# Stick-breaking attention weights: from key tiles with softplus sums on TensorE to whole rows with sigmoids and a scan on VectorE

## The chip, the cores and the metric

The kernel runs on the 8 NeuronCores of one Trainium2 chip. Every core runs the same program on its own 128 rows of the sequence, and no core waits for another. The metric is the device time of the slowest core, in microseconds.

## The reference, cut to what matters

One layer of a hybrid encoder with 1024 tokens and a model width of 1024, in float32. After a norm and one wide projection there are two attention branches, a gated merge with `w_out`, and a gated MLP with a short convolution. The change touches the second branch only, stick-breaking attention with 8 heads of 64:

```python
z = jnp.einsum('bqhd,bkhd->bhqk', qb, kb).astype(jnp.float32) * scale
causal = kpos[None, :] < qpos[:, None]
log_beta = jax.nn.log_sigmoid(z)
log_keep = jnp.where(causal, jax.nn.log_sigmoid(-z), 0.0)
after = lax.cumsum(log_keep, axis=3, reverse=True) - log_keep
w = jnp.where(causal, jnp.exp(log_beta + after), 0.0)
outs.append(jnp.einsum('bhqk,bkhd->bqhd', w, vb.astype(jnp.float32)))
```

So the weight of key s for query t is sigmoid(z[t,s]) times the product of (1 - sigmoid(z[t,j])) over the keys j between s and t.

## The kernel before, in words

**Work per core.** Each core owns 128 queries and 2 halo queries ahead of them, which the convolution needs (Q = 130 columns). The tokens are rotated so that a core's own rows are the last of 1024 keys. Each core computes the keys and values of all 1024 tokens for itself. Most products are split: a float32 matrix is written as a high part in fp32r and a low part (the rest), and three products (high-high, high-low, low-high) stand for one. ScalarE makes the high part by a copy, VectorE the low part by a subtraction.

**Weights.** 120 blocks of 128 x 1024 float32 come from memory on SP's queue, in the order of `SLOTS`, into a ring of 4 buffers (RA); 12 more (RBW) are used from the last V product on. A load into a buffer waits until the block before in that buffer has been split or multiplied (`w_load`, `raw_free`). Blocks of kind K and V are split (`hi` on ScalarE, `lo` on VectorE); Q, gate, `diff_out`, `sb_out` and `out` are multiplied as they are.

**Order.** `steps` is one list written out in Python. Each engine walks it and issues what it has to do for each step, so the order on every engine is that of the list, and semaphores tie the engines. `project(n, fill)` places the products of block n in parts (4 for K, 8 for the second half of a stick-breaking V, 1 for Q, gate and `diff_out`); behind each part come the evacuations of the groups finished before (`ev`), then one entry of `fill`, then, behind part 0, low parts of weights to come. Their high parts stand ahead of the first part. Groups of products take PSUM banks in turn: four banks at first, three (0, 1, 2) from K block 2 of the stick-breaking branch on.

**The stages** are: sums of squares and keys, values and queries of the differential branch; its attention, beside the products of stick-breaking K 0, K 1 and V 0 (100 to 180 us); stick-breaking Q, K 2, K 3 and V 1 (180 to 256 us); gates and `diff_out` (256 to 307 us); then `sb_out`, `out`, the MLP and the last norm.

**Stick-breaking attention before.** Keys lie on the partitions. There are 4 pairs of heads and 8 tiles of 128 keys, from the last to the first: 32 tiles of 128 keys x 260 columns (two heads x 130 queries). Step `("sb", s)` holds pieces of several tiles in a pipeline. For one tile: TensorE makes the scores z with 3 products against QB, a zero-padded query matrix (L1570); ScalarE copies them scaled (L834), or VectorE adds the mask in the last two key tiles (L1137); VectorE takes the absolute value (L1143), ScalarE exp and ln (L839, L849), VectorE the softplus (L1158) and its two parts (L1163, L1165). TensorE adds sums over later keys: 2 products with the triangular matrix `suffix` (L1537), and 2 with `prefix` for all tiles but the first of a pair (L1528). VectorE subtracts (L1150), ScalarE takes exp twice (L843, L845), GpSimd the low part (L1311), and TensorE multiplies with the values, 2 products (L1551). `y_of` adds the four quarters of a pair's result (L1118 to L1123). The 38 steps are spread over the parts from K block 2 to the twelfth gate.

**Other places the text speaks of.** `subln` is the norm behind the differential attention (L1519 and around). `zero_q` clears QB. `("ev", g)` of a stick-breaking K is a copy on ScalarE (L757) and a subtraction on VectorE (L1017); those of the differential branch have a scaling by the row norm ahead of them (L1015). `sigmoid` (L855) is that of the gates.

## Time and profile before

| what | value |
|---|---|
| median of 3 runs | 445.38 us (445.0 to 445.99) |
| the profiled execution | 446.5 us |
| its span on the slowest core (core 5) | 444.5 us |
| spans of the 8 cores | 443.3, 440.6, 443.1, 440.7, 441.0, 444.5, 442.3, 441.6 us |
| mean granted clock of TensorE, cores 0 to 7 | 0.997, 0.997, 0.998, 0.997, 0.997, 0.990, 0.997, 0.990 |
| busy on core 5: TensorE, VectorE, ScalarE, GpSimd | 430.2, 273.5, 220.9, 38.2 us |

The profiled execution's time is that of the whole launch; the span is from the first to the last instruction of one core. Busy time of an engine is the time in which it has at least one instruction under way. Times in the rows are microseconds from the start of the trace, on core 5 where no other is named; a granted clock of 1.00 is full speed.

### The profile page before, as it was taken

Reading aid. Unit: us, or ns where it says so; the run is one execution under the profiler, and the core shown is the slowest. Engines: PE = TensorE matmul, PEld = TensorE weight load, DVE = VectorE, ACT = ScalarE, POOL = GpSimd, SP = SyncE. Lnnn points to the kernel's source line nnn. Section 1 sums busy time; section 2 is a strip of 40 time slices with the busy share of each in tenths; the row PEclk is TensorE's granted clock in tenths of the full one; section 3 lists DMA queues with packets and bytes.
Section 4 is the critical chain, followed back from the end, with each engine's and each line's share of the span. In section 5 each row is a group of like instructions: output and inputs, shape, how many; then the busy total and the mean of one; then the engine's idle time right before and its main releaser. Section 6 shows DMA issues by size and latency. Waiting matters only on the chain.

```text
span 444.5 us, 7774 instructions; the slowest of 8 cores (440.6 to 444.5 us)
## 1 busy us (share of the span) xinstructions
PE 430.2 (97%) x2974; PEld 389.1 (88%) x2974; DVE 273.5 (62%) x597; ACT 220.9 (50%) x444; POOL 38.2 (9%) x58
## 2 busy tenths in 40 slices
PE   8899999999999999999999989999999999999992
PEld 7689997799977899887999989999999988889981
DVE  2695724574134543355887987864475887787773
ACT  4873422323233231255665665552386766666654
POOL 1005000100000010002222222230000000000001
PEclk9999999999999999999999999999999999999996
DMA  7993040232101100202140089997999999999401
GB/s 187 315 284 118 1 129 14 96 114 76 49 0 49 47 2 1 94 1 95 49 144 1 1 264 306 342 357 220 285 326 319 284 323 331 333 324 323 166 1 47
DMA packets 21477, 71.34 MB, mean 161 GB/s; under 512 B 2424, under 2 KB 3868, under 8 KB 21440
## 3 DMA queue, kind: packets, MB, share of 16 engines
q1 hardware_dynamic: 21152, 70.32, 49.0%
q8 instruction: 24, 0.39, 0.4%
q10 hardware_dynamic: 288, 0.52, 0.3%
q14 instruction: 13, 0.11, 0.1%
HBM read 70.31 MB, written 0.52 MB: 159 GB/s over the span
## 4 chain that ended last, share of the span: by engine, by line
PE 88%; DVE 4%; DMA 4%; ACT 2%; issue 1%; SPq 0%; POOLq 0%; POOL 0%; ACTq 0%; DVEq 0%
PE PS L1394 13%; PE PS L1380 10%; PE PS L1413 10%; PE PS L1439 9%; PE PS L1620 8%; PE PS L1640 7%; PE PS L1677 5%; PE PS L1351 4%; PE PS L1599 3%; PE PS L1481 3%; DMA XT<-in_xt 3%; PE PS L1570 2%; PE PS L1551 2%; PE PS L1584 2%; PE PS L1512 2%; PE PS L1428 2%
## 5 line engine op out<-in xcount | busy, mean ns | idle before, releaser
L1394 PE MATMUL PS<-HT,WA 128*128 128x512 f32 x288 | 70.6, 397 | 0.0
L1394 PEld LDWEIGHTS PS<-HT,WA 128*128 128x128 f32 x288 | 52.9, 188 | 12.8 <-issue 0.7
L1380 PE MATMUL PS<-WA,HT 128*128 128x256 f32 x384 | 47.9, 282 | 0.0
L1413 PE MATMUL PS<-WA,HT 128*128 128x256 f32 x384 | 47.4, 283 | 0.0
L1413 PEld LDWEIGHTS PS<-WA,HT 128*128 128x128 f32 x384 | 46.0, 188 | 0.9 <-issue 0.8
L1380 PEld LDWEIGHTS PS<-WA,HT 128*128 128x128 f32 x384 | 46.4, 188 | 0.5 <-issue 0.4
L1620 PEld LDWEIGHTS PS<-H,RBW 128*128 128x128 f32 x288 | 34.9, 190 | 1.4
L714 ACT ACTIVATE WA<-RA 128x1024 fp32r<-128x1024 f32 x23 | 24.2, 1050 | 23.2 <-DMA RA<-in_weights 12.9
L1620 PE MATMUL PS<-H,RBW 128*128 128x130 f32 x288 | 35.2, 275 | 0.0
L1311 POOL TENSOR_TENSOR WX<-WF,WX 128x260 fp32r<-128x260 f32 x32 | 25.1, 785 | 109.4 <-ACT WF L845 109.4
L943 DVE TENSOR_TENSOR WA<-RA,WA 128x1024 fp32r<-128x1024 f32 x23 | 28.0, 1219 | 4.3 <-ACT WA L714 4.1
L1439 PE MATMUL PS<-HQ,RA 128*128 128x130 f32 x256 | 30.6, 274 | 0.0
L1439 PEld LDWEIGHTS PS<-HQ,RA 128*128 128x128 f32 x256 | 29.7, 190 | 0.1
L1061 DVE CUSTOM_DVE_ANT_1 PS<-PS,packed 128x768 f32<-128x768 f32 (+1 forms) x10 | 9.6, 965 | 31.1 <-PE PS L1481 17.0
L790 ACT ACTIVATE PR<-PS,nmax 128x1024 f32<-128x1024 f32 (+1 forms) x10 | 11.2, 1115 | 32.5 <-DVE nmax L1064 26.9
L1351 PE MATMUL PS<-HT,WA 128*128 128x512 f32 x96 | 23.8, 401 | 2.2 <-DVE HT L927 1.2
L1351 PEld LDWEIGHTS PS<-HT,WA 128*128 128x128 f32 x96 | 17.5, 187 | 8.2 <-DVE HT L927 2.0
L1640 PE MATMUL PS<-WA,HX 128*128 128x512 f32 (+1 forms) x90 | 22.4, 390 | 0.0
L834 ACT ACTIVATE ZC<-PS,rr 128x260 f32<-128x260 f32 x24 | 11.4, 476 | 21.2 <-PE PS L1570 14.0
L943 DVE TENSOR_TENSOR WA<-RBW,WA 128x1024 fp32r<-128x1024 f32 x18 | 21.9, 1216 | 0.0
L1150 DVE TENSOR_TENSOR WF<-ZC,PS 128x260 f32<-128x260 f32 x32 | 13.5, 421 | 11.5 <-PE PS L1537 11.5
L1677 PE MATMUL PS<-WA,GH 128*128 128x512 f32 x78 | 20.3, 400 | 0.0
(175 smaller groups left out, 787.2 us busy)
## 6 DMA issues: line engine op xcount, KB each, us to landing
RBW<-in_weights SPq DMA_DIRECT2D x72, 512.0 KB, 8.3
RA<-in_weights SPq DMA_DIRECT2D x48, 512.0 KB, 6.4
XT<-in_xt SPq DMA_DIRECT2D x7, 512.0 KB, 12.3
RA<-in_weights SPq DMA_DIRECT2D x4, 256.0 KB, 9.1
XO<-in_xt SPq DMA_DIRECT2D x1, 520.0 KB, 13.6
BT<-in_rel_win SPq DMA_DIRECT2D x1, 512.0 KB
GF<-in_norm_final_g SPq DMA_DIRECT2D x1, 512.0 KB, 8.0
XT<-in_xt ACTq DMA_DIRECT2D x1, 256.0 KB, 3.2
```

The source lines that it names most:

```text
L714: act.activation(pair(n)[:, 0, :], raw(n), ACT.Copy).then_inc(w_hi, 1)
L943: dve.tensor_tensor(pair(n)[:, 1, :], raw(n), pair(n)[:, 0, :].bitcast(f32), ALU.subtract).then_inc(w_lo, 1)
L1150: dve.tensor_tensor(WF[:, s % 3, :], ZC[:, s % 4, :], bank(6, 2 * Q), ALU.subtract).then_inc(b_ar, 1)
L1311: pool.tensor_tensor(WX[:, x % 3, 1, :], WF[:, x % 3, :], WX[:, x % 3, 0, :].bitcast(f32), ALU.subtract).then_inc(b_wl, 1)
L1351: last = pe.matmul(bank(groups[2 * n + c][4]), w[:, i, k, :], HT[:, j, k, c * 512:(c + 1) * 512], start=k == 0 and i == j, stop=k == KT - ...
L1380: last = pe.matmul(PS[:, groups[g][4], part % 2 * 256:(part % 2 + 1) * 256], HT[:, j, 4 * kh + k, part * P:(part + 1) * P], w[:, i, k, :], ...
L1394: last = pe.matmul(bank(groups[g][4]), w[:, i, k, :], HT[:, j, k, c * 512:(c + 1) * 512], start=k == 0 and i == j, stop=k == KT - 1 and i ...
L1413: last = pe.matmul(PS[:, groups[g][4], x * 256:(x + 1) * 256], HT[:, j, 4 * kh + k, kt * P:(kt + 1) * P], w[:, i, k, :], start=kh == 0 and ...
L1439: last = pe.matmul(bank(groups[g][4], Q), w[:, k, :], HQ[:, k, :], start=k == 0, stop=k == KT - 1)
L1620: last = pe.matmul(bank(2 * (f % 2), Q), w[:, k, :], H2[:, k, :], start=k == 0, stop=k == KT - 1)
L1640: last = pe.matmul(bank(2 * (g % 2) + 1, width), HX[:, a, k, :], w[:, b, x, :], start=k == 0 and a == b, stop=k == KT - 1 and a == 1)
L1677: last = pe.matmul(bank(4 + c), GH[:, f % 4, a, :], w[:, b, c * 512:(c + 1) * 512], start=f == 0 and a == b, stop=f == NF - 1 and a == 1)
```

## The change

The stick-breaking weights are computed with queries on the partitions, a whole row of 1024 keys at a time. There are 10 items: for each half of the heads (u = 0, 1) one of the two halo queries of four heads (36 rows), and four of one head each (128 rows). For an item:

- `z`: TensorE makes scores into PSUM, 3 products per 512 keys, for both heads of a pair at once from 64 partitions each (four times), or for the halo queries from the zero-padded QZ (twice); VectorE adds the mask over the last 256 keys in place.
- `sig`: ScalarE writes sigmoid(-z) to KEEP and sigmoid(z) to BETA, 1024 wide each, two buffers each.
- `scan`: VectorE runs `tensor_tensor_scan` over KEEP from the last key to the first, then multiplies BETA by KEEP shifted by one.
- `wt`: TensorE transposes the weights in 8 products; ScalarE copies 512 columns twice (high part), VectorE subtracts twice (low part), GpSimd copies in the two halo columns.
- `wav`: TensorE multiplies values and weights in 8 products of 260 columns; `y` adds the quarters as before, with one bank for all heads.

The places of these steps are written out by name, one entry for each part of the products. Q block 1 now comes ahead of K block 2. The K blocks get the row norm's scaling on VectorE, all four of them. The key tiles' steps, the triangles, QB and `zero_q` go. QD and QZ are used again for the stick-breaking queries. The sigmoid's function table is loaded in `subln`. The packed constants grow from 380 to 632 columns.

```diff
     k_blocks("s", 0, 2)
     v_halves("s", 0)
     one("Q", "s", 0)
+    one("Q", "s", 1)
     k_blocks("s", 2, 3)
-    one("Q", "s", 1)
+    one("Q", "s", 2)
     k_blocks("s", 3, 4)
-    one("Q", "s", 2)
     one("Q", "s", 3)
...
+        project_to(at["K", "s"][2], [[("subln",)]])
...
+        project_to(FIRST_HELD + 2, [many(*x.split()) for x in (
+            "z0 sig0", "scan0 sub_y0 sub_y1", "z1 sig1 sub_y2 sub_y3", "scan1", "wt0 sig2", "scan2", "wt1", "",
+            "wav0 wt2", "y0", "wav1 z2 sig3", "y1 scan3 sig4", "scan4", "wt3", "z3 sig5", "wav2 wt4 scan5", "y2",
+            "wav3 z4 sig6", "y3 wt5 scan6 sig7", "scan7", "", "wt6", "", "", "wav4 wt7", "y4", "", "wav5 z5 sig8",
+            "y5 scan8 sig9", "scan9", "", "wt8", "", "wav6 wt9", "y6")])
...
-        stream(("ev", late.pop()))
-        stream(("ev", NG - 3))
+        stream(("ev", late.pop()), ("wav", 2 * NPAIR - 1))
+        stream(("ev", NG - 3), ("y", 2 * NPAIR - 1))
...
+                    act.preload_act_table_set("sigmoid_and_others")
+
+                def sig(x):
+                    rows, g, _, b = sb_item(x)
+                    z = two_banks(b)[0:rows, :]
+                    act.wait_ge(b_m, g + 1)
+                    if x >= 2:
+                        act.wait_ge(b_w, x - 1)
+                        act.wait_ge(b_tr, 2 * (x - 1))
+                    act.activation(KEEP[0:rows, x % 2, 0:S], z, ACT.Sigmoid, scale=-1.0).then_inc(b_kp, 1)
+                    act.activation(BETA[0:rows, x % 2, :], z, ACT.Sigmoid).then_inc(b_be, 1)
+
+                def wt(x):
...
+                    if h:
+                        act.wait_ge(b_av, h)
...
+                    for c in range(2):
+                        act.wait_ge(b_tr, 2 * x + c + 1)
+                        act.activation(WX[:, 4 * c:4 * c + 4, 0, HALO:Q],
+                                       bank(b + c).rearrange("p (k q) -> p k q", k=4), ACT.Copy).then_inc(b_wh, 1)
...
-                        if fam == "d":
-
-                            if g == 0:
-                                dve.wait_ge(s_rb, 1)
-                            dve.tensor_tensor(bank(b), bank(b), RB[:, at], ALU.mult).then_inc(p_sc, 1)
+                        if g == 0:
+                            dve.wait_ge(s_rb, 1)
+                        dve.tensor_tensor(bank(b), bank(b), RB[:, at], ALU.mult).then_inc(p_sc, 1)
...
+                def z(g):
+                    dve.wait_ge(b_z, g + 1)
+                    if g % 3 == 0:
+                        at = PS[0:HROWS, 5, 512 - WIN:512]
+                        dve.tensor_tensor(at, at, sb_mask_h, ALU.add).then_inc(b_m, 1)
+                        return
+                    at = PS[:, 4:8, :].rearrange("p (r c) s -> p r c s", c=2)[:, :, 1, 512 - WIN:512]
+                    m = sb_mask.rearrange("p (r s) -> p r s", r=1).to_broadcast((P, 2, WIN))
+                    dve.tensor_tensor(at, at, m, ALU.add).then_inc(b_m, 1)
+
+                def scan(x):
+                    rows = sb_item(x)[0]
+                    dve.wait_ge(b_kp, x + 1)
+                    keep = KEEP[0:rows, x % 2, 0:S][:, ::-1]
+                    dve.tensor_tensor_scan(keep, keep, ones[0:rows, 0:1].to_broadcast((rows, S)), 1.0,
+                                           ALU.mult, ALU.mult).then_inc(b_sc, 1)
+                    dve.wait_ge(s_z, 1)
+                    dve.wait_ge(b_sc, x + 1)
+                    dve.wait_ge(b_be, x + 1)
+                    dve.tensor_tensor(BETA[0:rows, x % 2, :], BETA[0:rows, x % 2, :], KEEP[0:rows, x % 2, 1:S + 1],
+                                      ALU.mult).then_inc(b_w, 1)
+
+                def wt(x):
...
+                    for c in range(2):
+                        dve.wait_ge(b_wh, 2 * h + c + 1)
+                        dve.tensor_tensor(WX[:, 4 * c:4 * c + 4, 1, HALO:Q],
+                                          bank(b + c).rearrange("p (k q) -> p k q", k=4),
+                                          WX[:, 4 * c:4 * c + 4, 0, HALO:Q].bitcast(f32),
+                                          ALU.subtract).then_inc(b_wl, 1)
...
+                def z(g):
+                    u, r = divmod(g, 3)
+                    if r == 0:
+                        pe.wait_ge(q_lo, 2 * (NH + 2 * u + 2))
...
+                    pairs = (2 * u, 2 * u + 1) if r == 0 else (2 * u + r - 1,)
+                    for c in range(2):
+                        for p in pairs:
+                            for a, b in ((0, 0), (1, 0), (0, 1)):
+                                for x in range(2 if r else 1):
+                                    at = slice(64 * x, 64 * x + 64)
+                                    keys = KB[p][:, b, c * 512:(c + 1) * 512]
+                                    q, keys = (QD[at, p, a, HALO:Q], keys[at]) if r else (QZ[:, a, p, :], keys)
+                                    last = pe.matmul(PS[0:P if r else HROWS, 4 + 2 * x + c, :], q, keys,
+                                                     start=p == pairs[0] and a == b, stop=p == pairs[-1] and b == 1)
+                    last.then_inc(b_z, 1)
+
+                def wt(x):
+                    rows, _, h, b = sb_item(x)
+                    pe.wait_ge(b_w, x + 1)
+                    if h is None:
+                        if x:
+                            pe.wait_ge(b_y, NPAIR)
...
+                def wav(h):
+                    p, r = divmod(h, 2)
+                    pe.wait_ge(b_wl, 2 * h + 2)
+                    pe.wait_ge(b_hc, h + 1)
+                    pe.wait_ge(*read(last_group("V", "s", p // 2)))
+                    if h:
+                        pe.wait_ge(b_y, h)
+                    for j in range(KT):
+                        last = pe.matmul(bank(3, 2 * Q), VS[p // 2][:, j, p % 2, 2 * r * 64:(2 * r + 2) * 64],
+                                         WX[:, j, :, :].rearrange("p a q -> p (a q)"),
+                                         start=j == 0, stop=j == KT - 1)
+                    last.then_inc(b_av, 1)
```

In the list, `z0` and `z3` are the halo scores, `z1`, `z2`, `z4`, `z5` those of the four pairs; items 0 and 5 are the halo items, items 1 to 4 and 6 to 9 the heads 0 to 7. The 35 entries go with K 2 (4 parts), Q 2, K 3 (4), Q 3, V 1 (8), gates 0 to 7, `diff_out` 0 to 3, and gates 8 to 12, in this order.

## Rows read from the trace of the kernel before

**Rows 1.** The page: busy us and share of the span; GB/s in 40 slices.
```profile
PE 430.2 (97%) x2974; PEld 389.1 (88%) x2974; DVE 273.5 (62%) x597; ACT 220.9 (50%) x444; POOL 38.2 (9%) x58
...
GB/s 187 315 284 118 1 129 14 96 114 76 49 0 49 47 2 1 94 1 95 49 144 1 1 264 306 342 357 220 285 326 319 284 323 331 333 324 323 166 1 47
```

**Rows 2.** Windows: length, busy us (instructions) by engine, clock, DMA share, GB/s.
```profile
100.00:180.27 80.27, 80.27 (x572) 71.88 (x571) 30.84 (x68) 22.84 (x43) 2.24 (x3) 1.00 0.10 31
180.27:254.04 73.77, 72.03 (x506) 66.39 (x505) 52.60 (x133) 43.06 (x111) 12.86 (x16) 1.00 0.16 58
254.04:307.47 53.43, 52.28 (x454) 51.86 (x453) 38.28 (x112) 27.17 (x71) 12.26 (x17) 1.00 0.91 296
```

**Rows 3.** Timeline of TensorE: start, length, line, count [idle before]; K, key tile, V, gates.
```profile
186.25 2.95 PE L1394 MATMUL PS<-HT,WA 128*128 128x512 f32 x12
189.04 1.04 PE L1519 MATMUL PS<-SU,ones 128*128 128x260 f32 x4
...
224.29 0.40 PE L1528 MATMUL PS<-SPR,prefix 128*128 128x260 f32 x2
...
225.01 0.53 PE L1570 MATMUL PS<-QB,K 128*128 128x260 f32 x3
225.37 3.00 PE L1380 MATMUL PS<-WA,HT 128*128 128x256 f32 x24
228.21 0.40 PE L1537 MATMUL PS<-SPR,suffix 128*128 128x260 f32 x2
...
256.15 3.74 PE L1439 MATMUL PS<-HQ,RA 128*128 128x130 f32 x32
259.65 0.48 PE L1528 MATMUL PS<-SPR,prefix 128*128 128x260 f32 x2
```

**Rows 4.** Timeline of TensorE: products behind an idle time of the window.
```profile
185.82 0.60 PE L1570 MATMUL PS<-QB,K 128*128 128x260 f32 x3 [0.80 <-DVE QB L1038]
...
261.52 0.48 PE L1551 MATMUL PS<-WX,VS 128*128 128x260 f32 x2 [1.15 <-issue]
```

**Rows 5.** Timeline of TensorE: scores and transposes of a differential head, with what follows.
```profile
158.86 1.67 PE L1481 MATMUL PS<-K,QD 64*128 64x512 f32 x12
160.46 8.79 PE L1380 MATMUL PS<-WA,HT 128*128 128x256 f32 x72
169.09 1.04 PE L1501 MATMUL PS<-ident,PR 128*128 128x128 f32 x8
169.88 5.93 PE L1380 MATMUL PS<-WA,HT 128*128 128x256 f32 x48
```

**Rows 6.** Groups by form, VectorE: count | busy us, mean ns | idle before.
```profile
L1017 DVE TENSOR_TENSOR K<-PS,K 128x512 fp32r<-128x512 f32 x16 | 11.0, 688 | 11.0 <-ACT K L757 11.0
...
L939 DVE TENSOR_TENSOR acc<-acc,SQX 128x1024 f32<-128x1024 f32 x7 | 8.5, 1214 | 0.1
...
L1118 DVE TENSOR_REDUCE YT<-PS 64x130 f32<-64x260 f32 x8 | 3.4, 430 | 2.1 <-PE PS L1551 2.0
...
L969 DVE TENSOR_REDUCE rr<-AT 128x8 f32<-128x1024 f32 x1 | 1.2, 1220 | 0.0
```

**Rows 7.** Groups by form, ScalarE: count | busy us, mean ns | idle before.
```profile
L714 ACT ACTIVATE WA<-RA 128x1024 fp32r<-128x1024 f32 x23 | 24.2, 1050 | 23.2 <-DMA RA<-in_weights 12.9 <-PE PS L1413 3.4 <-PE PS L1394 2.7
...
L790 ACT ACTIVATE PR<-PS,nmax 128x1024 f32<-128x1024 f32 x8 | 8.9, 1116 | 21.4 <-DVE nmax L1064 21.4
...
L808 ACT ACTIVATE AT<-PS 128x512 f32<-128x512 f32 x4 | 2.4, 597 | 7.2 <-PE PS L1501 7.2
```

**Rows 8.** The line of the weight loads, those issued from 178 to 200 us.
```profile
DMA to landing us min/median/max: 4.6/5.0/5.5
```

**Rows 9.** Windows of core 5, columns as in rows 2.
```profile
436.00:438.00 2.00, 2.00 (x6) 1.32 (x4) 0.69 (x1) 0.03 (x1) 0.00 (x0) 0.50 0.00 0
```

**Rows 10.** Timeline of TensorE: the last products of core 5, then of core 0.
```profile
435.60 2.79 PE L1677 MATMUL PS<-WL,GH 128*128 128x512 f32 x6 [2.02 <-DVE WL L943]
...
435.15 1.65 PE L1677 MATMUL PS<-WL,GH 128*128 128x512 f32 x6 [2.01 <-DVE WL L943]
```

More of the change, by code:

```diff
@@ L173, in build @@
         ones = sbuf(ctx, "ones", [P, P])
-        suffix = sbuf(ctx, "suffix", [P, P], f32r)
-        prefix = sbuf(ctx, "prefix", [P, P], f32r)
         packed = sbuf(ctx, "packed", [P, sum(w for _, w in PACK)])
@@ L475, in diff_pair @@
                     [("turn", i + 1)], [], [("av", i + 1)], [("score", i + 2, 0), ("score", i + 2, 1)], [], [],
-                    [("turn", i + 2)], [], [("av", i + 2)] + ([("zero_q",)] if u else [])]
-        NT = NPAIR * KT
-        tiles = [(p, j) for p in range(NPAIR) for j in reversed(range(KT))]
+                    [("turn", i + 2)], [], [("av", i + 2)]]
         at = {s: [n for n, x in enumerate(SLOTS[:FIRST_OUT]) if x[:2] == s] for s in
@@ L610, in halo_cols, with sb_item, sb_halo @@
             return PS[:, 4:6, 0:4 * HROWS].rearrange("p a (k c) -> p a k c", k=4)[:, :, :, c:c + 2 * HALO]
-        def z_read(x):
-            def masked(y):
-                return tiles[y][1] >= KT - 2
-            return b_zm if masked(x) else b_zc, sum(1 for y in range(x + 1) if masked(y) == masked(x))
+        def sb_item(x):
+            u, r = divmod(x, 5)
+            if r == 0:
+                return HROWS, 3 * u, None, 4
+            return P, 3 * u + 1 + (r - 1) // 2, 4 * u + r - 1, 4 + 2 * ((r - 1) % 2)
+        def sb_halo():
+            return PS[:, 3, :].rearrange("p (k r c) -> p k r c", k=KT, r=2)[:, :, :, 0:2 * HALO]
         def so_banks(i):
@@ new lines, in wt @@
+                def wt(x):
+                    rows, _, h, b = sb_item(x)
+                    pe.wait_ge(b_w, x + 1)
+                    if h is None:
+                        if x:
+                            pe.wait_ge(b_y, NPAIR)
+                        else:
+                            pe.wait_ge(*read(max(g for g in range(NG) if groups[g][4] == 3)))
+                    for j in range(KT):
+                        w = BETA[0:rows, x % 2, j * P:(j + 1) * P]
+                        o = PS[:, 3, j * 64:j * 64 + rows] if h is None else PS[:, b + j // 4, j % 4 * P:(j % 4 + 1) * P]
+                        last = pe.transpose(o, w, ident[0:rows, 0:rows])
+                        if h is not None and j % 4 == 3:
+                            last.then_inc(b_tr, 1)
+                    if h is None:
+                        last.then_inc(b_tr, 2)
@@ L1682, in down @@
                         last.then_inc(f_dn, 1)
-                run = {"mm": mm, "row_sums": row_sums, "score": score, "turn": turn_, "av": av, "subln": subln, "sb": sb,
-                       "sb_out": sb_out, "out": out_, "norm2": norm2, "a": up_a, "b": up_b, "b_turn": b_turn,
+                run = {"mm": mm, "row_sums": row_sums, "score": score, "turn": turn_, "av": av, "subln": subln,
+                       "z": z, "wt": wt, "wav": wav, "sb_out": sb_out, "out": out_, "norm2": norm2, "a": up_a, "b": up_b, "b_turn": b_turn,
                        "rows": rows, "down": down}
```

308 lines of the change are left out of this document (99 added, 209 removed).

## The prediction

> **What bounds the kernel now.** I read the page's busy line first: TensorE works 97% of the span [rows 1]. So the time is TensorE's work plus its stalls, and the question for any edit is what it adds to either. The change lies between the first stick-breaking query projection (180.27 us) and the first product of `sb_out` (307.47), so I cut the trace there [rows 2]: 127.2 us, TensorE busy 124.3 at full clock, VectorE 91, ScalarE 70. The timeline then gives the pitch at which products follow one another [rows 3]: of a key tile's step, prefix, suffix and values take 0.24 us each, the scores 0.36.
>
> **TensorE's work.** In the window stand 8 K parts of 2.79 us, 8 V parts of 2.84, 24 products of Q, gate and `diff_out` kind of 1.72 (3.50 for two, the slowest pair) and the sub-norm 0.7: 22.3 + 22.7 + 41.3 + 0.7 = 87.0 [rows 3]. Of stalls over 0.4 us there are four, 0.80, 0.45, 0.49 and 1.15 [rows 4] (the first and the last stand there), together 2.9. The rest, 127.2 - 87.0 - 2.9 = 37.3 us, is stick-breaking work with its switches between product types. By pitch it is 32 x 0.36 + (32 + 28 + 32) x 0.24 = 33.6, so the switches are about 3.7.
>
> The change puts in its place: halo scores twice, 12 products of 512 columns like a K part, 2 x 2.79 = 5.6; pair scores four times 1.60 = 6.4 (12 products from 64 partitions, two running together); ten sets of eight transposes at 0.79 = 7.9 [rows 5], a little less for the two small ones; values 8 heads x 8 x 0.12 = 7.7. Sum 27.3 with the two small sets at about 0.5, with about 1.0 for fewer switches 28.3. The work falls by 9.0 us, and if the four old stalls go, by 11.9 in all.
>
> **Costs on the other engines.** A VectorE pass over 1024 from two inputs is 1.21 us, one of 512 out of PSUM 0.69, the reduction in y 0.43 (y with its two adds about 1.07) [rows 6]; on ScalarE 1024 out of PSUM is 1.12, 512 out of PSUM 0.60, a weights' high part 1.05 [rows 7]. An item of the new chain is a mask (0.42 or 0.69), two sigmoids (2.2), scan, product (1.21), transposes, two copies (1.2) and two subtractions (1.38). Ten items with their reads load VectorE no more than before; its busy time does not decide, its order does.
>
> The scan is in no row. Below it costs a plain pass, 1.21 us; less is excluded, as it reads and writes 1024 elements, and a running sum over 1024 costs 1.22 [rows 6]. Above it costs two passes, 2.44, since each element has two operations, of which one needs the element before. I take 2.4: the reduction, the nearest row, carries one operation from element to element, and the scan has a second beside it.
>
> The Trainium skill says here ("DVE: opcode table, instruction layouts, handler registers and perf-mode slots", section "Datapath and trigger behaviour") that the built-in `tensor_tensor_scan` routes its result backward and runs at half throughput. By that page the scan would be about 2.3 us, an estimate, and the sum below less than 1 us smaller; no row here shows it.
>
> **New stalls of TensorE, in program order.** I walked the engines' queues with these durations, from the same start of 180.27; passes of 130 columns and less count about 0.3.
>
> 1. *First halo scores.* They need Q0 and Q1 converted. Q1 now stands ahead of K block 2, so the weights of K block 3 take the buffer that Q0 leaves at 182.2, and their high part stands on ScalarE's queue ahead of Q0's copy. Loads land after 4.6 to 5.5 us there [rows 8]. Land at about 186.8, high part 1.05, copy 0.3, two small VectorE steps 0.6, low part 1.21, Q1's read 0.3, copy 0.3, 0.6, handovers 0.3: ready at about 191; TensorE is there at 187.5. 3.5 us (2.7 to 4.5), where the first scores waited 0.80 before. The sub-norm and the sigmoid's table load, moved here, end near 186 and lie in the same wait for the landing.
> 2. *First values.* VectorE has scan 1, the scaling of K block 2, low parts of two weights and scan 2 ahead of head 0's subtractions: 0.6 (0 with a scan of 1.21).
> 3. *Values of heads 1 and 3*, all heads in one bank: y of the head before stands behind K's scaling and low part (0.7) and behind scan 5 and a read of V (1.3, or 0.3). 2.0 (1.0).
> 4. *Second halo's transposes.* By `b_y` they wait for y 3. From the end of pair 2's scores: mask 0.69, two sigmoids 2.2, ScalarE's and VectorE's reads of the last V group about 0.85 each, y 1.07, handovers 0.2 = 5.9, beside which stands one gate product, 1.72. 4.2 us, whatever the scan costs.
> 5. *Gate banks.* Gates have three banks in turn, and their reads stand on VectorE behind scans 6 and 7, then 8 and 9. A scan with its product is 3.6 us, two gates 3.4. I count 0.8 + 1.1 + 1.1 + 1.3 = 4.3; with a scan of 1.21 nothing.
>
> Sum 14.6 with the slow scan, 8.7 with the fast one. The window then ends 14.6 - 11.9 = 2.7 us later, or 3.2 earlier.
>
> **The clock.** In the tail of the kernel before, TensorE sits idle 2.02 us for a low part. On core 5 the granted clock falls there to 0.50, 1.2 of 2.4 GHz [rows 9], and the six last products take 2.79 us; on core 0, after the same wait at full clock, 1.65 [rows 10]. All eight cores have that wait; by their mean clocks two fell. Stalls 1 and 4 are about twice as long, so on the slowest core I expect one or two falls. A fall costs nothing at the least, since a slower TensorE uses up stall 5; at the most some 5 us each, if half speed lasts as long as the 11 us that ended core 5's span. I take 2.5 in all, nearer the lower end because stalls 2, 3 and 5 lie behind the falls and absorb part of it.
>
> **Edits at nothing.** K blocks 0 and 1 get four scaling passes of 0.69 during the differential heads; VectorE is busy 30.8 of 80.3 us there [rows 2], and by the same walk the copy that they delay most still ends some 2 us ahead of its product; without that cover, up to 2.8. GpSimd's eight halo copies run beside the high and low parts of the same head; uncovered 0.6 each. The packed constants grow by 126 KB, under 0.5 us of a stream that the first products don't wait for. The removed triangles were made beside loads; uncovered they would give back under 1 us. Behind the window all is as before.
>
> **Sum.** Profiled execution 446.5 us, span 444.5. 446.5 - 9.0 - 2.9 + 14.6 + 2.5 = 451.7. The profiled one lies 1.1 above the median of 445.38, so 450.6 in its terms.
>
> **Rivals.** *A, faster:* the scan costs one pass and the clock holds: 445.4 - 3.2 = 442.2. For it: every pass of two inputs over 1024 costs 1.21. Against it: two chained operations, and stalls 1 and 4, which stay. *B, slower still, by the clock alone:* both long stalls bring it to half on the slowest core for stretches like the last 11 us, with little absorbed: 450.6 + 5 = 455.6. It decides once TensorE is idle for longer than the 2.02 us of [rows 10]. Against it, a gate at half speed takes 3.4 us and no longer waits for a bank. *C, no difference:* the walk overstates the stalls, as consecutive instructions overlap by 0.08 to 0.1 us and K block 3 lands early; stalls of 12 and no fall, 445.5. *D, the weights are the bound behind 254 us,* so that work saved there is given back: 98 blocks, 51.4 MB, at the 331 GB/s of the slices near the end take 155 us, at the best of 357 take 144 [rows 1], where some 160 are used. If the window shrinks by 3 they still fit; no chance of its own.
>
> **How the numbers follow.** Forecast 0.60, A 0.16, B 0.14, C 0.10. A measurement of this kernel can tell 0.2%, 0.9 us, from no change. Slower by more: forecast and B, 0.74. Within: C, 0.10. Faster: A, 0.16. The forecast's own range is 447 to 454; to hold 8 in 10 it is stretched to 443.5 and 456.
>
> **What would show it.** TensorE idle before the first 36-row scores (about 3.5 us) and before the second halo's transposes (about 4.2, released by y on VectorE); scans of 2.4 us; gate products that wait for VectorE's reads four times; granted clock under 1 between 185 and 290 us; products of the stick-breaking lines adding to some 27 us at full clock. I am wrong if scans take 1.2, if K block 3's weights are there before ScalarE asks, or if the clock stays full and the stalls stay under 12.

## The result, and the profile of the changed kernel

The changed kernel takes 451.6 us (451.2 to 451.7 in three runs), the kernel before 445.7: ratio 1.0125, interval 1.0101 to 1.0150. In some executions of most kernels here, the one before too, two or more cores ran at a lower mean clock and the time was 461 to 503 us; these are left out of the comparisons, except for two kernels that ran so every time (one of four of the changed kernel, at 469.3 with cores 2 and 3 at 0.93, and three of six of the experiment that puts y 3 first). So the change made the kernel 1.25% slower, where 450.6 was forecast. Its profiled execution took 451.56 us with a span of 449.6 on core 5; the eight cores lie between 444.9 and 449.6.

From the page: the busy line, the granted clock in 40 slices, and the scan's group (out<-in, busy, mean ns of one | idle before it).

```profile
PE 428.3 (95%) x2910; PEld 382.5 (85%) x2910; DVE 264.1 (59%) x485; ACT 191.9 (43%) x324; POOL 15.8 (4%) x32
...
PEclk9999999999999999879999979999999999999999
...
L1114 DVE TENSOR_TENSOR_SCAN KEEP<-KEEP,ones 128x1024 f32<-128x1024 f32 (+1 forms) x10 | 22.8, 2285 | 1.8 <-ACT KEEP L821 1.7
```

Every engine is busy for less time than in [rows 1], and the kernel is slower. Three slices show a clock that fell. The window of the change runs here from the first stick-breaking query projection (179.42) to the first product of `sb_out` (313.56). It is cut at the start of the gates; columns as in [rows 2].

```profile
179.42:259.11 79.69, 75.27 (x491) 63.84 (x489) 47.60 (x73) 28.53 (x45) 1.77 (x4) 0.96 0.17 60
259.11:313.56 54.45, 49.16 (x406) 47.87 (x405) 31.25 (x55) 12.85 (x19) 2.78 (x4) 0.94 0.87 281
```

The window is 134.1 us long where it was 127.2 [rows 2]. TensorE is busy for 124.4 of them, as long as before (124.3), but with fewer products and at a lower mean clock, and it stands idle for 9.7 where it stood for 2.9. The fence has all its waits over 0.15 us in the window, some products to compare, the window's end, and the last six products of the core. Timeline of TensorE, columns as in [rows 3]:

```profile
183.79 2.98 PE L1371 MATMUL PS<-HT,WA 128*128 128x512 f32 x12
189.64 5.33 PE L1526 MATMUL PS<-K,QZ 128*36 128x512 f32 x12 [2.87 <-DVE QZ L1022]
...
226.46 1.20 PE L1555 MATMUL PS<-WX,VS 128*128 128x260 f32 x8 [0.18 <-DVE Y L1144]
...
229.18 8.89 PE L1357 MATMUL PS<-WA,HT 128*128 128x256 f32 x72
237.91 1.03 PE L1541 MATMUL PS<-ident,BETA 128*128 128x128 f32 x8
...
241.65 2.93 PE L1526 MATMUL PS<-K,QZ 128*36 128x512 f32 x12
...
256.39 1.19 PE L1555 MATMUL PS<-WX,VS 128*128 128x260 f32 x8 [1.37 <-DVE Y L1144]
...
264.77 1.04 PE L1541 MATMUL PS<-ident,BETA 36*128 36x36 f32 x8 [3.61 <-DVE Y L1144]
265.74 8.03 PE L1416 MATMUL PS<-HQ,RA 128*128 128x130 f32 x48
...
274.48 5.54 PE L1416 MATMUL PS<-HQ,RBW 128*128 128x130 f32 x48
...
296.08 2.03 PE L1416 MATMUL PS<-HQ,RBW 128*128 128x130 f32 x16 [0.73 <-DVE TD L1026]
...
299.93 3.82 PE L1416 MATMUL PS<-HQ,RBW 128*128 128x130 f32 x32 [0.95 <-DVE TD L1026]
...
313.56 7.33 PE L1570 MATMUL PS<-Y,RBW 128*128 128x130 f32 x64
...
441.77 1.66 PE L1663 MATMUL PS<-WL,GH 128*128 128x512 f32 x6 [2.04 <-DVE WL L935]
```

The two long waits matter, and the lengths behind them. The 12 products of the first halo scores take 5.33 us behind the wait of 2.87; the same 12 of the second halo take 2.93 at 241.65. Three gates take 8.03 behind the wait of 3.61, the next three 5.54. The clock says why. Windows of core 5, the last columns being the granted clock, DMA share and GB/s:

```profile
191.00:194.00 3.00, 3.00 (x9) 1.25 (x8) 0.00 (x0) 0.00 (x0) 0.00 (x0) 0.50 0.02 5
265.00:268.00 3.00, 3.00 (x18) 2.93 (x18) 1.90 (x2) 2.06 (x3) 1.61 (x1) 0.50 0.83 250
197.00:200.00 3.00, 3.00 (x15) 2.47 (x14) 2.91 (x2) 0.40 (x1) 0.00 (x0) 1.00 0.00 0
```

Behind each long wait TensorE works at 1.2 of its 2.4 GHz for some microseconds, then at full clock again. This happened behind the first wait on seven cores (all but core 0) and behind the one of 3.61 on all eight. How long it lasted differs: the window is 130.5 us on core 0 and 134.1 on core 5, the longest.

The new chain on the other engines, grouped by form (count | busy us, mean ns | idle before), VectorE and then ScalarE:

```profile
L1114 DVE TENSOR_TENSOR_SCAN KEEP<-KEEP,ones 128x1024 f32<-128x1024 f32 x8 | 18.3, 2286 | 0.7 <-ACT KEEP L821 0.6
...
L1119 DVE TENSOR_TENSOR BETA<-BETA,KEEP 128x1024 f32<-128x1024 f32 x8 | 9.8, 1226 | 0.7
```

```profile
L821 ACT ACTIVATE KEEP<-PS 128x1024 f32<-128x1024 f32 x8 | 8.2, 1029 | 21.7 <-DVE PS L1108 21.7
```

Last, ScalarE's timeline ahead of the first long wait:

```profile
183.82 1.28 ACT L811 ACT_TABLE_LOAD   x1
185.11 1.06 ACT L704 ACTIVATE WA<-RA 128x1024 fp32r<-128x1024 f32 x1
186.08 0.30 ACT L765 ACTIVATE QD<-QF 128x130 fp32r<-128x130 f32 x1
188.57 0.31 ACT L765 ACTIVATE QD<-QF 128x130 fp32r<-128x130 f32 x1 [2.19 <-DVE QF L1012]
```

The high part of K block 3's weights (L704) follows the table load without a gap, and Q0's copy follows the high part. The prediction had this high part wait for its landing, and named weights that are there before ScalarE asks as a sign of being wrong. That sign is here.

### The profile page after: what moved, and what is told of

It reads as the page before. It is cut to its first block and busy times, and to the rows that moved or that the text cites. A ratio compares the mean times of both kernels' runs of the same rounds, so it can differ in the third digit from the quotient of the medians.

```text
span 449.6 us, 7305 instructions; the slowest of 8 cores (444.9 to 449.6 us)
## 1 busy us (share of the span) xinstructions
PE 428.3 (95%) x2910; PEld 382.5 (85%) x2910; DVE 264.1 (59%) x485; ACT 191.9 (43%) x324; POOL 15.8 (4%) x32
## 5 line engine op out<-in xcount | busy, mean ns | idle before, releaser
L1371 PE MATMUL PS<-HT,WA 128*128 128x512 f32 x288 | 69.4, 395 | 0.0
L1371 PEld LDWEIGHTS PS<-HT,WA 128*128 128x128 f32 x288 | 53.7, 189 | 12.6 <-issue 1.3
L1357 PE MATMUL PS<-WA,HT 128*128 128x256 f32 x384 | 48.3, 284 | 0.0
L1390 PE MATMUL PS<-WA,HT 128*128 128x256 f32 x384 | 48.0, 285 | 0.0
L1357 PEld LDWEIGHTS PS<-WA,HT 128*128 128x128 f32 x384 | 46.8, 191 | 1.0 <-issue 0.7
L1390 PEld LDWEIGHTS PS<-WA,HT 128*128 128x128 f32 x384 | 46.6, 192 | 0.9 <-issue 0.8
L1416 PE MATMUL PS<-HQ,RA 128*128 128x130 f32 x256 | 33.0, 288 | 0.0
L1416 PEld LDWEIGHTS PS<-HQ,RA 128*128 128x128 f32 x256 | 32.1, 203 | 0.7 <-issue 0.4
L704 ACT ACTIVATE WA<-RA 128x1024 fp32r<-128x1024 f32 x23 | 24.2, 1053 | 14.4 <-DMA RA<-in_weights 8.1
L1046 DVE CUSTOM_DVE_ANT_1 PS<-PS,packed 128x768 f32<-128x768 f32 (+1 forms) x10 | 9.6, 964 | 28.8 <-PE PS L1458 14.6
L1328 PE MATMUL PS<-HT,WA 128*128 128x512 f32 x96 | 23.4, 396 | 2.3 <-ACT WA L686 1.1
L821 ACT ACTIVATE KEEP<-PS 128x1024 f32<-128x1024 f32 (+1 forms) x10 | 10.3, 1027 | 32.9 <-DVE PS L1108 21.7
L1328 PEld LDWEIGHTS PS<-HT,WA 128*128 128x128 f32 x96 | 17.7, 188 | 7.8 <-issue 1.6
L744 ACT ACTIVATE K<-PS 128x512 fp32r<-128x512 f32 x16 | 9.6, 599 | 34.4 <-DVE PS L1005 16.3
L1114 DVE TENSOR_TENSOR_SCAN KEEP<-KEEP,ones 128x1024 f32<-128x1024 f32 (+1 forms) x10 | 22.8, 2285 | 1.8 <-ACT KEEP L821 1.7
L840 ACT ACTIVATE WX<-PS 128x512 fp32r<-128x512 f32 x16 | 8.7, 597 | 30.7 <-PE PS L1541 30.7
```

The source lines that it names most:

```text
L704: act.activation(pair(n)[:, 0, :], raw(n), ACT.Copy).then_inc(w_hi, 1)
L1114: dve.tensor_tensor_scan(keep, keep, ones[0:rows, 0:1].to_broadcast((rows, S)), 1.0, ALU.mult, ALU.mult).then_inc(b_sc, 1)
L1328: last = pe.matmul(bank(groups[2 * n + c][4]), w[:, i, k, :], HT[:, j, k, c * 512:(c + 1) * 512], start=k == 0 and i == j, stop=k == KT - ...
L1357: last = pe.matmul(PS[:, groups[g][4], part % 2 * 256:(part % 2 + 1) * 256], HT[:, j, 4 * kh + k, part * P:(part + 1) * P], w[:, i, k, :], ...
L1371: last = pe.matmul(bank(groups[g][4]), w[:, i, k, :], HT[:, j, k, c * 512:(c + 1) * 512], start=k == 0 and i == j, stop=k == KT - 1 and i ...
L1390: last = pe.matmul(PS[:, groups[g][4], x * 256:(x + 1) * 256], HT[:, j, 4 * kh + k, kt * P:(kt + 1) * P], w[:, i, k, :], start=kh == 0 and ...
```

## The experiments

The theory: the change saves products, and loses more by waits that come from the order on VectorE's and ScalarE's queues, by the clock falls behind the two long ones, and by the length of the scan. The rivals: the scan alone is the loss; or the clock is. Each ratio below is to the kernel before, run beside it; a difference between two of the kernels is uncertain by about 1 us.

**Keep TensorE busy in the two long waits.** 13 throwaway products fill the first and 17 the fourth; nothing else moves.

```diff
+                        if u == 0:
+                            pe.wait_ge(n_rt, 2)
+                            for _ in range(13):
+                                pe.matmul(bank(6, P), ones[:, :], ones[:, :], start=True, stop=True)
...
+                            g1 = group_of[SLOTS.index(("gate", 1)), 0]
+                            wait_bank(pe, g1)
+                            for _ in range(17):
+                                pe.matmul(bank(groups[g1][4], P), ones[:, :], ones[:, :], start=True, stop=True)
```

> The changed kernel with 13 throwaway products (ones by ones, 128 columns) on TensorE ahead of the wait for the first halo scores, and 17 ahead of the wait for y 3 in front of the second halo's transposes. Both stalls stay as they are, but TensorE is busy in them, so this prices the clock alone. Theory 1 (the two long stalls bring the clock down, and that costs on its own): granted clock full from 10 to 440 us on every core, first halo scores 12 products in 2.8 us where they took 5.3, the four gates behind the second halo at 1.75 each, and the kernel 3 to 5 us faster than the changed one: 446.5 to 448.5. Some of the gain on the second stall comes back as waits for the gates' banks (0.8 + 1.1). Rival (half speed is absorbed by waits that would have come anyway): within 1 us of the changed kernel, 450.6 to 452.6, with bank waits grown by what the clock gave.

449.8 us, ratio 1.0098 (1.0077 to 1.0119). No fall is left in the window. Core 7's timeline of TensorE:

```profile
190.00 2.96 PE L1530 MATMUL PS<-K,QZ 128*36 128x512 f32 x12
...
258.87 3.96 PE L1542 MATMUL PS<-ones 128*128 128x128 f32 x34
...
267.83 2.03 PE L1416 MATMUL PS<-HQ,RA 128*128 128x130 f32 x16 [0.60 <-DVE GD L1030]
...
271.54 5.61 PE L1416 MATMUL PS<-HQ,RBW 128*128 128x130 f32 x48 [0.82 <-DVE GD L1030]
...
438.88 2.67 PE L1671 MATMUL PS<-WL,GH 128*128 128x512 f32 x6 [2.05 <-DVE WL L935]
```

Its window:

```profile
179.77:310.66 130.89, 126.24 (x954) 114.76 (x953) 78.77 (x128) 41.52 (x64) 4.55 (x8) 1.00 0.46 154
```

The first halo scores take 2.96 again, and two waits for gate banks appear that the slow clock had covered. The window is 130.9 us long, 3.2 shorter than on core 5 of the changed kernel. In the kernel's time 451.6 - 449.8 = 1.8 us is left of that (1.2 by the ratios, whose intervals overlap), less than the 3 to 5 expected: on this core, the slowest here, the last six products ran at half clock, 2.67 for 1.66. The rival that the clock is the loss is refuted: with no fall in the window the kernel is still 1% slower than the one before.

**A plain product in the scan's place.** The running product along the keys is left out.

```diff
-                    dve.tensor_tensor_scan(keep, keep, ones[0:rows, 0:1].to_broadcast((rows, S)), 1.0,
-                                           ALU.mult, ALU.mult).then_inc(b_sc, 1)
+                    dve.tensor_tensor(keep, keep, ones[0:rows, 0:1].to_broadcast((rows, S)),
+                                      ALU.mult).then_inc(b_sc, 1)
```

> The changed kernel with the scan replaced by a plain product of KEEP with the ones, in place, same operands and waits: the running product over the keys is left out, so the weights are not the reference's. It prices the scan's second 1.07 us per item (2.28 measured, 1.21 for a plain pass). Theory 1 (order and clock, not the scan's length, hold most of the loss): the two long waits stay (2.9 and 3.6 us) and both clock falls; the waits for y 2 (1.37) and for the gates' banks (0.73 + 0.95) shrink to near nothing: 1.5 to 3 us faster than the changed kernel, 448.5 to 450. Rival (VectorE's chain of scans sets the pace of the whole window, so that ten scans of 1.07 us less come back nearly whole): 8 us or more faster, 443.5 or less.

447.4 us, ratio 1.0047 (1.0031 to 1.0063). Core 5's timeline of TensorE, its first wait and its last two of the window:

```profile
190.00 4.50 PE L1526 MATMUL PS<-K,QZ 128*36 128x512 f32 x12 [2.87 <-DVE QZ L1022]
...
254.47 1.21 PE L1555 MATMUL PS<-WX,VS 128*128 128x260 f32 x8 [0.30 <-DVE Y L1144]
...
262.88 1.04 PE L1541 MATMUL PS<-ident,BETA 36*128 36x36 f32 x8 [3.62 <-DVE Y L1144]
```

The wait for y 3 stays at 3.62; the one ahead of it falls from 1.37 to 0.30 and both bank waits go, 2.75 us in all. The scan's length costs 4.2 us here (3.5 by the ratios), more than the 1.5 to 3 expected; what goes beyond the waits is low clock that lasted less long on the slowest core (first halo scores 4.50 where they took 5.33). Even without the scan the changed kernel is no faster than before.

**Split K block 3's weights later.** Its high part now stands behind Q0's and Q1's copies.

```diff
-            in_reach = sum(1 for m in SPLIT if m < n + RAW_A)
+            in_reach = sum(1 for m in SPLIT if m < n + RAW_A - (SLOTS[n] == ("Q", "s", 1)))
```

> The changed kernel with the split of K block 3's weights (high part on ScalarE, low part on VectorE) one block later, behind the conversions of Q0 and Q1. The prediction put the wait before the first halo scores on this split. If that holds: Q0's copy comes 1.0 us and Q1's read 2.1 us earlier, the wait of 2.87 falls to about 0.8, and with it the clock's fall there: 2 to 4 us faster, 447.5 to 449.5. If the chain of VectorE up to the first values is what counts (as the kernel with the halo scores one part later suggests, where 4.8 us of waiting came back there), the shift must move that chain too, since it starts with the same scores: the first values then start about 2 us earlier than 219.6. If the wait stays near 2.9, the cause is the table load or the sub-norm ahead of it.

447.4 us, ratio 1.0037 (1.0025 to 1.0048). Core 3's timeline of TensorE:

```profile
187.78 2.98 PE L1526 MATMUL PS<-K,QZ 128*36 128x512 f32 x12 [0.79 <-DVE QZ L1022]
```

The first wait falls from 2.87 to 0.79, its clock fall is gone, and all later waits stay as they were. 4.2 us gained (3.9 by the ratios): 2.1 of the wait, the rest of the clock.

**Load the sigmoid's table later**, just ahead of the first sigmoid.

```diff
-                    act.preload_act_table_set("sigmoid_and_others")
...
+                    if x == 0:
+                        act.preload_act_table_set("sigmoid_and_others")
```

> The changed kernel with the sigmoid's table load (1.28 us) out of the sub-norm and just ahead of the first sigmoid, where ScalarE is idle for 5 us. In the changed kernel K block 3's high part follows the load without a gap, so the landing of the weights was not what ended last. If the weights are there by 184, the wait of 2.87 falls by up to 1.28; if they land at 185 or later, by nothing. Theory 1: 0.5 to 1.28 us off that wait, 450.3 to 451, the clock's falls unchanged. Rival (landing sets it, as predicted): 451.6.

450.4 us, ratio 1.0102 (1.0082 to 1.0121). Core 5's timeline of TensorE:

```profile
189.97 4.52 PE L1527 MATMUL PS<-K,QZ 128*36 128x512 f32 x12 [2.52 <-DVE QZ L1023]
```

Only 0.35 of the 1.28 us comes back; behind it the landing of K block 3's weights ends the wait after all. The clock fell behind this wait (2.4 to 2.6 us on the eight cores) on three (1, 5, 7); in the changed kernel, where it was 2.87 to 3.34, on seven.

**Put y 3 ahead of the second halo's mask.**

```diff
-            "wav3 z4 sig6", "y3 wt5 scan6 sig7", ...
+            "wav3 y3 z4 sig6", "wt5 scan6 sig7", ...
```

> The changed kernel with y of head 3 on VectorE moved ahead of the mask of pair 2's scores, so that it runs beside those scores and no longer behind two sigmoids and the last V group's reads. Theory 1: the wait of 3.61 us ahead of the second halo's transposes goes, and the second fall of the clock with it. The gates that follow then meet the bank waits that half speed had absorbed (up to 0.8 + 1.1), so the kernel is 3.5 to 5 us faster than the changed one: 446.5 to 448. Rival (the chain mask, sigmoids, scan 6, scan 7 sets the end of this stretch): only the clock's part comes back, the wait reappears at the transposes of head 4 or at the gates' banks, 450 to 451.

Ratio 1.0047 (1.0027 to 1.0067), from three runs of 446.8 to 448.3 us. Core 7's timeline of TensorE, where the wait of 3.61 was:

```profile
266.51 2.03 PE L1416 MATMUL PS<-HQ,RA 128*128 128x130 f32 x16 [1.82 <-DVE GD L1030]
...
270.23 5.61 PE L1416 MATMUL PS<-HQ,RBW 128*128 128x130 f32 x48 [0.81 <-DVE GD L1030]
```

The wait is gone, and 2.6 us of it come back two gates later, on banks that VectorE reads behind scans 6 and 7. So about 1 us of the wait is gained. The rest of the gain is the fall of the clock behind it, which is gone: 451.6 less 447.8, the middle of the three, is 3.8 us (3.5 by the ratios), as expected.

**Put the first halo scores one part later.** TensorE then has K block 2's next part ahead of them.

```diff
-            "z0 sig0", "scan0 sub_y0 sub_y1", "z1 sig1 sub_y2 sub_y3", "scan1", "wt0 sig2", "scan2", "wt1", "",
+            "", "z0 sig0", "scan0 sub_y0 sub_y1", "z1 sig1 sub_y2 sub_y3", "scan1", "wt0 sig2", "scan2", "wt1",
```

> The changed kernel with the first halo scores one part later (behind the second part of K block 2), and with them the steps up to the first head's transposes. Theory 1: K block 2's second part (2.8 us) covers the wait of 2.87, the clock doesn't fall there, and nothing behind is late, since the scores start at the same moment as before: 2.8 + 2.7 of clock = 5 us faster than the changed kernel, 446 to 447.5; granted clock full from 185 to 200 us. Rival (VectorE's chain of scans sets the pace from there on): the wait comes back as a stall at the first values, up to 3 us, and the kernel is only 1.5 to 3 us faster.

471.8 us, ratio 1.0586 (1.0565 to 1.0607): both theories missed. Core 7's timeline of TensorE, and a window of it:

```profile
219.49 2.10 PE L1555 MATMUL PS<-WX,VS 128*128 128x260 f32 x8 [4.78 <-DVE WX L1131]
...
231.59 9.89 PE L1357 MATMUL PS<-WA,HT 128*128 128x256 f32 x72
```

```profile
230.00:260.00 30.00, 30.00 (x213) 27.85 (x212) 17.43 (x21) 10.05 (x16) 0.42 (x2) 0.81 0.09 34
```

The wait had not gone; it stands at head 0's first values as 4.78 us, since VectorE's chain up to them ends where it ended. Behind it the granted clock is half, and then 0.81 for most of the time up to 388 us on all eight cores (72 products of V take 9.89 us; in the changed kernel, on the same core, 8.88). At least six cores were like this in every run of this kernel, so its time is mostly that of a clock.

**Both of these edits.**

> Both orders of the two kernels before in one. Theory 1: the gains add, since the two stretches are 60 us apart: 7.5 to 10 us faster than the changed kernel, 441.5 to 444, and so below the kernel before (445.7); granted clock full until the tail. Rival: they don't add, as VectorE's chain bounds the window; 445 to 448.

468.7 us, ratio 1.0521 (1.0497 to 1.0545): missed. In the profiled run the six cores with the level of 0.81 spanned 464 us and more; cores 4 and 5, which kept clear of it, 444.9 and 449.5. What the order alone is worth is not told by it.

**The first of these again, with its new wait filled** by 20 throwaway products ahead of head 0's values.

```diff
+                    if h == 0:
+                        pe.wait_ge(b_hl, 1)
+                        for _ in range(20):
+                            pe.matmul(bank(3, P), ones[:, :], ones[:, :], start=True, stop=True)
```

> The kernel with the first halo scores one part later, which waits 4.8 us before its first values and then ran at a granted clock of 0.81 for 150 us, with 20 throwaway products (ones by ones, 128 columns, into the bank that the values will use) ahead of that wait. Theory 1: the 0.81 level comes with the fall to idle and the restart, so with TensorE kept busy it stays away, and the kernel is at 447 to 450. Rival: it comes from the denser work around it (less idle than in the changed kernel), and then it comes here too, as the throwaway products are work as well: about 470.

452.1 us, ratio 1.0138 (1.0122 to 1.0155). Core 6's timeline of TensorE, and the window that answers to the last:

```profile
212.55 4.62 PE L1552 MATMUL PS<-ones 128*128 128x128 f32 x40
...
217.49 1.23 PE L1559 MATMUL PS<-WX,VS 128*128 128x260 f32 x8 [0.32 <-DVE WX L1131]
```

```profile
230.00:260.00 30.00, 27.78 (x219) 25.36 (x217) 16.51 (x21) 10.10 (x17) 0.22 (x1) 1.00 0.19 69
```

With TensorE kept busy, the level of 0.81 is nowhere, and 19.6 us are back. The time is that of the changed kernel: moving the first scores alone gains nothing, because the first values wait for the same chain.

**A new order of the whole list.** Only places move: the first scores one part later, each y right behind its values, scans 7 and 9 a part away from the ones before.

```diff
-            "z0 sig0", "scan0 sub_y0 sub_y1", ... "wt1", "", "wav0 wt2", "y0", ...
+            "", "z0 sig0", "scan0 sub_y0 sub_y1", ... "wt1", "", "", "wav0 y0 wt2", ...
```

> The changed kernel with another order of its steps and nothing else changed: first halo scores one part later, first values and all up to the fourth head's values two to one parts later, y of each head right behind its values, scan 7 and scan 9 one gate behind scans 6 and 8. Each engine does the same instructions. Theory 1: with every long wait covered by products, the window costs its products, 119 us, and about 1 to 3 us of short waits, against 134 in the changed kernel and 127 in the kernel before: 438 to 441, faster than both; granted clock full until the tail. Rival (the new path is bound by its chain of scans, whatever the order): no better than the kernel with y 3 earlier, 446 to 449. Should TensorE have one wait over 2 us left, the clock can fall behind it, as in the kernel with the halo scores one part later, and the time is then far above either.

443.4 us, ratio 0.9952 (0.9935 to 0.9968), 0.5% faster than before, short of the 438 to 441 expected. Core 6's timeline of TensorE shows the two waits that were left and not foreseen:

```profile
217.59 4.59 PE L1354 MATMUL PS<-WA,HT 128*128 128x256 f32 x24 [1.90 <-DVE K L1004]
...
244.17 2.93 PE L1523 MATMUL PS<-K,QZ 128*36 128x512 f32 x12 [1.63 <-DVE WX L1128]
```

The clock fell behind the wait of 1.90 on four of the eight cores: the 24 products there take 4.6 us on cores 0, 2, 6 and 7, and 3.1 on the others. So a fall came behind a shorter wait than the 2.02 of [rows 10].

**Both mended: the order, and K block 3 later.** The first scores stand where the change has them.

```diff
-            in_reach = sum(1 for m in SPLIT if m < n + RAW_A)
+            in_reach = sum(1 for m in SPLIT if m < n + RAW_A - (SLOTS[n] == ("Q", "s", 1)))
...
-            "wav0 wt2", "y0", "wav1 z2 sig3", "y1 scan3 sig4", "scan4", "wt3", "z3 sig5", "wav2 wt4 scan5", "y2",
-            "wav3 z4 sig6", "y3 wt5 scan6 sig7", "scan7", "", "wt6", "", "", "wav4 wt7", "y4", "", "wav5 z5 sig8",
-            "y5 scan8 sig9", "scan9", "", "wt8", "", "wav6 wt9", "y6")])
+            "", "wav0 wt2", "y0", "wav1 z2 sig3", "y1 scan3 sig4", "scan4", "wt3", "z3 sig5", "wav2 y2 wt4 scan5",
+            "", "", "wav3 y3 z4 sig6", "wt5 scan6 sig7", "", "scan7", "wt6", "", "", "wav4 y4 wt7", "",
+            "wav5 y5 z5 sig8", "scan8 sig9", "", "scan9", "wt8", "", "wav6 y6", "wt9")])
```

> The changed kernel with the two causes taken away that the runs so far named: K block 3's split one block later (as in the run that showed a wait of 0.79 there), the first half of the steps in the changed kernel's places, and from the fourth head's values on the places of the reordered kernel (y right behind its values, the last pair of the first half one part later, scans 7 and 9 a gate apart from 6 and 8). The waits left should be 0.79 + 0.18 + 0.60 + 0.36 = about 2 us, none over 1, so the clock stays full to the tail: window 119.2 + 2 = 121.5 us, against 125.5 in the reordered kernel (443.45 in all): 439 to 440.5. Rival (VectorE's chain is what holds): some wait of 2 us comes back and the time is 442 to 444, no better than the reordered kernel.

439.4 us, ratio 0.9853 (0.9829 to 0.9877): 1.5% faster than the kernel before, and as expected. Core 3's timeline of TensorE with all waits over 0.15 us in the window, then the window itself:

```profile
179.71 1.95 PE L1416 MATMUL PS<-HQ,RA 128*128 128x130 f32 x16
...
187.85 2.98 PE L1526 MATMUL PS<-K,QZ 128*36 128x512 f32 x12 [0.79 <-DVE QZ L1022]
...
221.96 1.20 PE L1555 MATMUL PS<-WX,VS 128*128 128x260 f32 x8 [0.19 <-DVE Y L1144]
...
261.86 2.03 PE L1416 MATMUL PS<-HQ,RBW 128*128 128x130 f32 x16 [0.60 <-DVE GD L1030]
...
284.04 2.03 PE L1416 MATMUL PS<-HQ,RBW 128*128 128x130 f32 x16 [0.36 <-DVE TD L1026]
...
300.41 7.33 PE L1570 MATMUL PS<-Y,RBW 128*128 128x130 f32 x64
```

```profile
179.71:300.41 120.70, 118.76 (x894) 107.79 (x893) 78.78 (x128) 41.43 (x64) 4.55 (x8) 1.00 0.49 166
```

The waits add to 1.9 us, the clock is full, and the window is 120.7 long where it was 127.2 [rows 2].

**The same order with the plain product**, the running product left out again.

> The first kernel of this set with the scan replaced by a plain product with the ones (the running product over the keys is left out, so the weights are not the reference's). Theory 1: with every chain covered by products, ten scans of 1.07 us less leave the time where it is, within 1 us of that kernel: 438.5 to 440.5. Rival (the scans bound the window even in this order): 3 us or more faster than it.

437.6 us, ratio 0.9815 (0.9792 to 0.9838). In this order the scan's length costs 1.8 us (the two intervals overlap), where it cost 4.2 in the order of the change: over the 1 us expected, under the rival's 3.

## Why the prediction came out near

The direction and its reason held: the change takes work from TensorE and gives back more in waits. The time was 1.0 us off. But the terms were not each as near as that; three missed, by more than the total did, and that they offset one another was luck. The prediction's clock term is net of the bank waits that a slow clock covers, and its stalls are those at full clock, so the measured terms are put the same way. In the window, on the slowest core:

| term | predicted | measured | from |
|---|---|---|---|
| TensorE's work at full clock | -9.0 | -5.5 | 124.3 [rows 2] to 118.8 (new order, full clock) |
| old stalls gone | -2.9 | -2.9 | 127.2 - 124.3 [rows 2] |
| new stalls, at full clock | +14.6 | +11.1 | the six waits above, 9.7, and the 0.60 and 0.82 that the slow clock covered |
| clock, net of what it covers | +2.5 | +4.2 | 124.4 busy less 118.8, less the 1.4 covered |
| window | +5.2 | +6.9 | 134.1 - 127.2 |

The work of the new order (the kernel of 439.4 us) stands for that of the change, as it issues the same products. The window grew by 1.7 more than forecast, and yet the span grew by 5.1 where 5.2 was forecast: the window began 0.85 earlier, and what follows it is 1.0 shorter, since before, this core's tail ran at half clock [rows 9, 10] and here its last six products take 1.66 us. No term of the prediction stood for that, so this too was luck.

**The work: failed by 3.5.** The stick-breaking products were sized rightly on both sides. Added up from the start of each piece to the start of the next, without the idle time, they take 36.8 us in the window before, where the prediction had 37.3 as a remainder, and 28.4 in the new order, where it had 28.3. (Its own terms add to 27.0 and not 27.3, so by its rows it should have said 28.0.) What failed is the step that leaves all the other products at their old length. By the same count they take 87.5 before and 90.4 in the new order, 2.9 more, though they are the same products: V 0.8, Q, gates and `diff_out` together 2.2, the sub-norm 0.2, and K 0.3 less. The rest of the 3.5 is the old remainder, 0.5 too large. For one, three V parts in a row take 8.73 us here (229.18 to 237.91), 2.91 each, where one ahead of a key tile's pieces took 2.84 [rows 3]. Why they take longer among other neighbours no run isolates.

**Stall 1: 2.87 for 3.5, its cause named by the wrong end.** K block 3's split is what delays Q0's copy, as the later split shows (0.79 left). But the table load was not hidden in the wait for the landing; it ends when the high part begins, and the landing binds only 0.35 us before that. Two causes of nearly one length stood side by side, and taking away one gave 0.35. The terms listed for this stall add to 4.0, which the prediction rounded to 3.5.

**Stall 2: none for 0.6; stall 3: 1.55 (0.18 and 1.37) for 2.0.** Both are small terms from long sums of durations. That consecutive instructions overlap by 0.08 to 0.1 us, as rival C had it, would shorten such sums; how much of the miss it is was not worked out.

**Stall 4: 3.61 for 4.2, and "whatever the scan costs" held:** 3.62 with the plain product. y 3 on VectorE releases it, as predicted, and with y 3 put first it is gone.

**Stall 5: 3.1 for 4.3 at full clock.** With the clock kept, all four bank waits are there: 0.60, 0.82, 0.73 and 0.95 for 0.8, 1.1, 1.1 and 1.3. In the changed kernel only the last two are seen, 1.68 us, since the gates ahead of the first two ran at half clock and came late enough. The prediction had named this cover, and took it off in the clock's term. Each of the five stalls came out shorter than its sum, together by 3.5; this is the second step that missed.

**The clock: 4.2 net for 2.5, on the slowest core.** The falls came at the two places named and on more cores than in the tail before, where two of eight had one. Gross they cost 5.6 us on core 5, of which 1.4 would have been bank waits anyway. With both long waits filled the window was 3.2 us shorter; the throwaway products take 6.9 us where the waits took 6.5. So the term was too small, inside the bounds of nothing to 5 us for a fall. Rival B had its condition fulfilled (waits over 2.02 us) and its price refuted: half clock lasted some 6 us behind each wait, not 11.

**The scan: 2.29 us for 2.4.** No row of the kernel before held a scan; the choice near the top of the range from 1.21 to 2.44 was right. The plain pass beside it takes 1.23 (L1119), a ratio of 1.86. The Trainium skill has half throughput for the built-in scan ("DVE: opcode table, instruction layouts, handler registers and perf-mode slots", section "Datapath and trigger behaviour"), and the trace is near that. Rival A fell with it, and its time would have been missed even with a fast pass: with the plain product the kernel took 447.4, not 442.2, because the clock still fell and the work was 3.5 more than summed.

**Rival C** asked for stalls of 12 us and no fall of the clock, 445.5. The stalls were even shorter, 11.1, but the clock fell; and with the falls filled the kernel still took 449.8, mostly because the work was 3.5 more than summed.

**The edits at nothing.** TensorE has no wait between 100 us and the window, so the earlier scalings of K were covered; the others were not tested one by one. Rival D is refuted: the window shrank by 6.5 us in the new order and what follows it kept its length (136.0), so the weights gave nothing back.

## What to carry to other kernels

When an edit takes work off the bound engine, walk the in-order queues of the helpers before counting the gain. A small step that releases the bound engine (y, a copy of the queries) belongs right behind its producer and ahead of anything long, and long passes such as a scan want a part between them in which bank reads can go. Price a loss of clock net of the waits that it covers, and say for each wait which of the two terms holds it. And don't count the products that stay at their old length when their neighbours change: here that missed 2.9 us.

## What was not expected of the hardware

A granted clock of 0.81, between the two levels of the traces above, followed the wait of 4.78 us, and held for most of 160 us; the same products with that wait filled ran at 1.00. But the wait is neither enough nor needed. In the kernel with both edits, core 4 had 4.79 us idle, and it and core 5 kept a clock of 0.99 beside cores 6 and 7 at 0.86. These two were at 0.81 long before the window, in steps that the edits leave alone. Core 6's window of it, the clock being the third number from the end:

```profile
100.00:150.00 50.00, 50.00 (x323) 45.35 (x322) 16.28 (x36) 12.56 (x24) 0.40 (x2) 0.81 0.18 64
```

Low mean clocks also stood in executions of other kernels: cores 2 and 3 at 0.93 in one of the changed kernel, at 0.91 in one of the kernel of 439.4 us, whose profiled execution has no wait over 0.79 in the window, and all four cores of a die at 0.81 to 0.84 in one of the kernel before. What sets it off is open.

The Trainium skill has such a level ("TensorE: Matmul & The Clock Gate", section "Part 1: The HAM clock gate (the "warmup" mystery)"): a limit on peak current takes a whole die to 13/16 of its clock once three of its cores run dense matmuls, and holds while the load lasts. The level agrees (0.81). The condition does not fit: all eight cores run the same dense products in the changed kernel at 1.00, and two cores of a die kept full clock while the other two did not. By that rule alone every execution of the kernel before would have run at 0.81; the profiled one had mean clocks of 0.99 and more on all cores. What the level costs is seen in the 19.6 us between the two runs above.
